# Third and fourth weight slabs of the first group behind a norm are split among the last four input tiles

## The edit

In the first group behind each norm, slab 2 is now split ahead of the last four `hhi` and `hlo` tiles and slab 3 between tiles 13 and 14, on ScalarE and on VectorE. TensorE's program is the same, and so are all instructions and buffers.

```diff
@@ ScalarE @@
             def first_group_after_norm(n, g, w_col, x_name):
-                split(g, 0)
-                split(g, 1)
-                for k in range(12, KT):
+                for s in range(3):
+                    split(g, s)
+                for k in range(12, 14):
                     h_hi(w_col, x_name, k)
-                for s in range(2, 8):
+                split(g, 3)
+                for k in range(14, KT):
+                    h_hi(w_col, x_name, k)
+                for s in range(4, 8):
                     split(g, s)
                 root(n)
@@ VectorE @@
                 split(g, 1)
                 for m in range(GM):
                     evac(3, m)
-                for m in range(GM):
-                    h_lo(n, w_col, name, 12 + m)
-                for s in range(2, 7):
+                split(g, 2)
+                for k in range(12, 14):
+                    h_lo(n, w_col, name, k)
+                split(g, 3)
+                for k in range(14, KT):
+                    h_lo(n, w_col, name, k)
+                for s in range(4, 7):
                     split(g, s)
```

## The program it belongs to

```python
x = x + jnp.concatenate([ya, yb, yc], axis=-1) @ p['w_out']
x = x + _cross_attention(_rmsnorm(x, p['norm_xa_w']), mem_k, mem_v, p['xa_wq'], p['xa_wo'])
f, ffn_buf = _conv_ffn(_rmsnorm(x, p['norm_ffn_w']), ffn_buf, p['ffn_w_gate'], p['ffn_w_up'], ...)
```

## Baseline

| what | value |
|---|---|
| median of three executions | 1915.94 us |
| the profiled execution | 1911.69 us, span 1909.6 us |
| TensorE busy | 1861.8 us (97%) |
| VectorE busy | 1087.9 us (57%) |
| ScalarE busy | 703.9 us (37%) |
| GpSimd busy | 238.1 us (12%) |
| chain that ended last, TensorE's share | 85% |
| TensorE waits for VectorE's `wlo` (line 2483), whole span | 6.1 us in 4 waits |
| GpSimd's squares and sums of tiles 12 to 15, first norm and second norm | 735.07 to 743.61 us, 1051.75 to 1060.27 us |
| granted TensorE clock, 741.5 to 745 us and 1058 to 1063 us | 1.00 and 0.71 |

### Profiler output for the unedited kernel

One profiled execution on the slowest core, in us unless ns is written; L12 is line 12 of the kernel. 1 busy time (PEld: TensorE's weight loads), 2 busy tenths in 40 slices (PEclk: granted clock), 3 DMA queues, 4 the chain that ended last, 5 costly groups with the idle time before them and its releaser, 6 DMA issues.

```text
span 1909.6 us, 32156 instructions
## 1 busy us (share of the span) xinstructions
PE 1861.8 (97%) x12350; PEld 1670.0 (87%) x12350; DVE 1087.9 (57%) x1923; ACT 703.9 (37%) x1051; POOL 238.1 (12%) x259
## 2 busy tenths in 40 slices
PE   7999999999999999999999999999999999999998
PEld 4866677777776999986699999999999999999997
DVE  4795697764445656444245655555555555455554
ACT  2100143543333434334234444333444445444444
POOL 1013300001115131000022200000000000003200
PEclk9999999999999999999999999999999999999999
DMA  6332353356565658547745555555555555554453
GB/s 208 100 99 89 90 197 115 106 176 190 173 188 174 228 165 286 165 175 268 274 151 161 152 166 164 162 163 163 163 164 164 164 154 157 164 163 157 161 165 105
DMA packets 157954, 316.45 MB, mean 166 GB/s; under 512 B 16938, under 2 KB 39482, under 8 KB 152931
## 3 DMA queue, kind: packets, MB, share of 16 engines
q1 hardware_dynamic: 136146, 296.01, 49.6%
q10 hardware_dynamic: 21723, 19.27, 3.2%
HBM read 300.78 MB, written 14.89 MB: 165 GB/s over the span
## 4 chain that ended last, share of the span: by engine, by line
PE 85%; DVE 2%; DMA 2%; ACT 2%; POOL 1%; issue 1%; ACTq 0%; SPq 0%; DVEq 0%; POOLq 0%
PE bank L710 21%; PE bank L1147 19%; PE bank L1149 19%; PE bank L1148 19%; PE bank L1248 2%; PE bank L1260 1%; PE bank L764 1%; PE bank L779 1%; DMA out_s_ssd<-s 1%; PE bank L1270 1%; DMA xT<-x_spill 1%; DVE wlo L2483 1%; DMA kv<-in_cache_mem_v 0%; DVE raw_lo L2325 0%; PE bank L1102 0%
## 5 line engine op out<-in xcount | busy, mean ns | idle before, releaser
L1147 PE MATMUL bank<-hhi,whi 128*128 128x288 f32 x2128 | 632.5, 297 | 7.9 <-DVE wlo L2483 6.1
L1148 PE MATMUL bank<-hlo,whi 128*128 128x288 f32 x2128 | 629.0, 296 | 0.0
L1149 PE MATMUL bank<-hhi,wlo 128*128 128x288 f32 x2128 | 626.8, 295 | 0.0
L2483 DVE TENSOR_TENSOR wlo<-raw,whi 128x1024 fp32r<-128x1024 f32 (+1 forms) x270 | 330.7, 1226 | 382.2 <-ACT whi L1637 379.2
L1637 ACT ACTIVATE whi<-raw 128x1024 fp32r<-128x1024 f32 (+1 forms) x270 | 283.1, 1049 | 512.2 <-PE bank L1149 510.3
L1147 PEld LDWEIGHTS bank<-hhi,whi 128*128 128x128 f32 x2128 | 399.7, 188 | 9.6 <-DVE wlo L2483 7.0
L1149 PEld LDWEIGHTS bank<-hhi,wlo 128*128 128x128 f32 x2128 | 402.0, 189 | 0.0
L1148 PEld LDWEIGHTS bank<-hlo,whi 128*128 128x128 f32 x2128 | 400.6, 188 | 0.1
L710 PE MATMUL bank<-hT,raw 128*128 128x288 f32 x1024 | 262.7, 415 | 1.2 <-DVE hT L1975 1.2
L710 PEld LDWEIGHTS bank<-hT,raw 128*128 128x128 f32 x1024 | 195.4, 194 | 60.1 <-issue 7.4
L1147 PE MATMUL bank<-ahi,whi 128*128 128x288 f32 x688 | 204.1, 297 | 3.5 <-DVE alo L2723 1.6
(11 more groups left out here) (477 smaller groups left out, 2004.9 us busy)
## 6 DMA issues: line engine op xcount, KB each, us to landing
raw<-in_ffn_w_down SPq DMA_DIRECT2D x86, 512.0 KB, 3.8
raw<-in_ffn_w_gate SPq DMA_DIRECT2D x80, 512.0 KB, 3.6
raw<-in_ffn_w_up SPq DMA_DIRECT2D x80, 512.0 KB, 3.6
raw<-in_w_in SPq DMA_DIRECT2D x64, 512.0 KB, 3.6
raw<-in_xa_wk SPq DMA_DIRECT2D x32, 512.0 KB, 3.9
raw<-in_xa_wv SPq DMA_DIRECT2D x32, 512.0 KB, 4.6
raw<-in_w_out SPq DMA_DIRECT2D x32, 512.0 KB, 3.9
raw<-in_xa_wq SPq DMA_DIRECT2D x32, 512.0 KB, 3.9
```

Of the source, the lines that this page charges most:

```text
L1147: pe.matmul(out, lhsT=wh[:, wo:wo + P], rhs=xh, start=first, stop=False)
L1148: pe.matmul(out, lhsT=wh[:, wo:wo + P], rhs=xl, start=False, stop=False)
L1149: return pe.matmul(out, lhsT=wl[:, wo:wo + P], rhs=xh, start=False, stop=last)
L2483: tt(wlo[:, s % 2, wsl], raw[:, s % 4, wsl], whi[:, s % 2, wsl].bitcast(F32), ALU.subtract)\
```

## Measured

Change in run time: -0.45%.

The kernel with the change took 1909.44 us (median of 22 executions, 1904.6 to 1916.21); beside it the kernel before took 1917.28 us (22 executions, 1911.34 to 1928.22). The ratio is 0.9955, with a 95% interval of 0.9941 to 0.9968. On 1917.28 us that is 8.6 us less, between 6.1 and 11.3. The two medians alone differ by 7.8 us. The forecast was 7.1 us less, to 1908.8 us.

What follows compares the result with a forecast made beforehand. TensorE bounds the kernel, working without a gap apart from one wait behind each norm. Losses of 3.11 and 4.38 us, together 7.5, less 0.4 that may stay, give some 7.1 us less: 1908.8 us, range 1905 to 1913.

Steps and rivals of the forecast that it cites:

- the wait costs more than its own idle time: Slab 2 behind each norm: idle of 2.85 us lengthens the slab, losing 3.11 us at the first norm, 4.38 at the second.
- the low clock at the second norm belongs to the wait: Second norm, slab 2: granted clock 0.71 after the wait, the step 7.58 us long, 4.38 us counted as lost.
- Why VectorE was late: Behind each norm: four `hlo` tiles (3.67 us) stand ahead of slab 2's split; GpSimd squares tiles at the same time.
- The schedule of VectorE after the change: Each norm: remainders of slab 2 at 738.2, slab 3 at 741.8, slab 4 at 744.9 to 745.4; up to 0.3 us stays.
- the wait might move on: Slab 3 or 4: full wait moves there with the lower clock, time stays 1917 us; chance of within 0.3%: 0.23.
- all later work shifts with TensorE: Behind the changed groups: all later work moves earlier with TensorE, for a sum of some 7.1 us.

## Looking back

### Why the prediction was right, and which step missed

The main cause is shown: TensorE waited 2.85 us behind each norm for the remainder of the third weight slab (slab 2), and the change makes that remainder in time. With restart and clock the two waits cost 3.11 and 4.38 us in the trace of before. In the traces the change takes 2.98 us off the stretch behind the first norm and 4.30 us off that behind the second, 7.3 us together, of which a cache load between the norms took back 0.43 us in its one trace. The timed gain is 8.6 us (6.1 to 11.3), the forecast was 7.1 us. That the forecast time, 1908.8 us, came within 0.7 us of the measured 1909.44 is partly luck: it was taken from a median of 1915.94 us, and the kernel before then measured 1917.28. What makes up the rest of the timed gain is not shown; it is less than the interval leaves open.

- **That the wait costs more than its own idle time** was right. With the new order at the second norm alone, the stretch behind it fell by 4.23 us, although the idle row (the idle time that the trace shows before the matmul) says 2.85. With it at the first norm alone, the stretch there fell by 2.98 us.
- **That the low clock at the second norm belongs to the wait** was right. In both traces with the wait of 2.85 us there, TensorE's granted clock was 0.71 or 0.69 in the 4.8 us behind it. Its matmuls started 0.24 us apart, the pace of 1.2 GHz, ten or eleven times in a row, and after that 0.13 us apart, the pace of 2.4 GHz. With no wait, or one of 0.50 or 1.32 us, the clock was 1.00. The low clock cost 1.27 us (4.38 less 3.11).
- **Why VectorE was late.** The prediction put it down to four remainder tiles (`hlo`) ahead of the slab's split, and named in passing that GpSimd squares tiles at the same time. The second is the larger part. With the old order and GpSimd's last four squares held back, the four remainder tiles took 1.79 us instead of 3.67, and the wait fell from 2.85 to 0.50 us. Both have to be there: without GpSimd's work 0.50 us of wait is left of the 2.85, and in the new order it is gone with GpSimd working as before. The Trainium skill, "SBUF — State Buffer", section "Who interferes with whom", says that a VectorE instruction with two SBUF inputs contends with a GpSimd instruction that reads SBUF. The traces agree: the tiles and the splits, both with two SBUF inputs, slow down, while the additions to `xT`, which take one input from a bank, need 1.54 us for four, with a GpSimd square of 0.67 us beside them or without it. The same page of the Trainium skill, section "Summary: rules for kernel authors", says that the second of the two to issue blocks until the first has finished. The trace comes near that: in the changed kernel a GpSimd square takes 0.67 us, and one that started 0.17 us behind a split of VectorE took 1.58 us and ended 0.52 us after the split.
- **The schedule of VectorE after the change** is the step that missed. The prediction gave each split 1.70 us, the pace that two of them had together in the old order, and had slab 3's remainder ready 0.05 us late and slab 4's between just in time and late; it wrote up to 0.3 us there, while its own numbers (745.4 less 744.95) make 0.45. Measured, the splits of slabs 2, 3 and 4 took 1.23, 1.46 and 1.82 us. The one for slab 2 began ahead of GpSimd's next square and kept its own pace, and slab 3 was 0.39 us early. The last one met GpSimd, and slab 4 was late by 0.14 us. So 0.28 us stayed for both norms, not 0.4: near, although the first two of the three splits were sized too slow and the last a little too fast.
- **That the wait might move on** to a later slab was the way to no gain. It did not happen with slab 3 between the two pairs of tiles. With slab 3 behind all four it did, in part: TensorE waited 1.32 us at each norm, and of the 7.3 us that the change gains in the traces 4.3 were left (1.54 and 2.76); the kernel took 1911.1 us.
- **That all later work shifts with TensorE** holds up to the issue of the last cache load of the attention between the norms, to 0.01 us. The load itself took between 8.00 and 10.61 us in the six traces, and TensorE waits for it. Behind it TensorE took 119.58 to 121.86 us to the second norm, longer where the granted clock in the first 6 us was lower (1.00 to 0.60). With the new order at the first norm alone, the two took back the whole 2.98 us in its trace: the load 2.41 us and the stretch behind it 0.64. Both vary with the old order as well (8.00 and 9.32 us, 121.22 and 120.93).

### What to carry to other kernels

When TensorE waits once at a seam between stages, look at what stands ahead of the missing buffer in the queue of the engine that makes it: here four tiles that were not needed until slabs 6 and 7 stood ahead of slab 2. Put the work in the order of its deadlines, and check each deadline in turn, since moving one item alone may only move the wait. Look also at whether GpSimd reads the same memory beside a late VectorE at that moment, and measure the gain of a few us between two events of the trace, as whole executions scatter by more.

### What the runs showed of the hardware

- In these traces a wait costs TensorE about 0.26 us more than its idle row says, even at full clock: idle times of 0.50, 1.32 and 2.85 us lengthened their slabs by 0.77, 1.58 and 3.11 us. A delay of 0.14 us left no idle row at all.
- The same wait of 2.85 us lowered the granted clock at the second norm in both traces that have it there (0.71 and 0.69), and left it at 1.00 at the first norm, also in two traces of two. Waits of 0.50 and 1.32 us left it alone at either norm. The length of the wait does not settle it: behind the last cache load the clock was 0.72 in the 6 us after a wait of 2.29 us, and 1.00 after one of 3.39 us in another trace. What makes the difference was not found.
- In the traces the granted clock between 460 and 600 us was 0.92 in one execution and 0.98 or 1.00 in five, with the same instructions. In the one at 0.92 the end of slab 1 at the first norm came at 749.98 us, in the five others at 738.37 to 742.13.
